# A hybrid decoder layer on eight cores: two zero fills of the set-up go from ScalarE to GpSimd

### What does this kernel compute?

```python
h = layer_norm(x, ln_in_g, ln_in_b)
z = h @ w_in
y_s5 = s5_mixer(z[..., :512], ...)      # bu = u @ bbar ; h_t = abar h_(t-1) + bu ; y = Re(c h) + d u ; GELU, GLU
y_lru = rglru_mixer(z[..., 512:1024], z[..., 1024:], ...)
y = concatenate([rms_norm(y_s5, g_s5), rms_norm(y_lru, g_lru)])
h = layer_norm(ALPHA * h + y @ w_mix_out, ln1_g, ln1_b)
h = layer_norm(ALPHA * h + memory_cross_attention(h, layer_norm(mem), w_q, w_k, w_v, w_o), ln2_g, ln2_b)
h = layer_norm(ALPHA * h + square(relu(h @ w_ff1)) @ w_ff2, ln3_g, ln3_b)

# in s5_mixer, of 32 groups with 64 complex states and 16 channels each
abar = exp(dt * (a_re + i a_im))
bbar = (abar - 1) / a * b
```

### What does the change do?

The two fills are issued by GpSimd as memsets, as the first instructions of its program and ahead of its waits for the inputs. ScalarE's two fills, the helper that made them, and the one-column `zero` tile they read are gone. The semaphore `su_z`, on which the block copies wait, is now raised by the memsets.

```diff
-    zero = ar.new("zero", [128, 1], F32)
...
-        DVE.memset(ones_ln[:], 1.0 / 1024.0)
-        DVE.memset(zero[:], 0.0).then_inc(S["consts"], 1)
+        DVE.memset(ones_ln[:], 1.0 / 1024.0).then_inc(S["consts"], 1)
...
         ACT.activation(at["irho"], at["are"], AF.Exp, scale=-8.0).then_inc(S["su_act"], 1)
-        ACT.wait_ge(S["consts"], 1)
-        act_zero(Gall[:].rearrange("p r q h t c -> p (r q h t c)"), 8192)
         ACT.wait_ge(S["su"], at["n_red"])
...
     def act_s():
 
         yield
-        act_zero(W4F[:].rearrange("p q h r s -> p (q h r s)"), 8192)
         yield
         act_setup_powers()
...
-    def act_zero(out, n):
-        ACT.activation(out, zero[:].to_broadcast([128, n]), AF.Copy).then_inc(S["su_z"], 1)
...
     def pool_program():
...
+        POOL.memset(Gall[:], 0.0).then_inc(S["su_z"], 1)
+        POOL.memset(W4F[:], 0.0).then_inc(S["su_z"], 1)
         POOL.wait_ge(S["d_bsl"], 16)
         POOL.wait_ge(S["d_csl"], 16)
         POOL.wait_ge(S["d_xt0"], 16)
```

### What did one profiled run look like?

The page is one execution under the profiler, slowest core; times in us unless marked ns, Lnnn a source line. Parts: engine busy times, 40 slices in busy tenths (PEclk is TensorE's granted clock), DMA queues, the critical chain, the costliest instruction groups (busy, mean ns, idle before and its releaser), DMA issues.

```text
span 1960.6 us, 30081 instructions; the slowest of 8 cores (1950.0 to 1960.6 us)
## 1 busy us (share of the span) xinstructions
PE 1733.0 (88%) x9340; PEld 811.5 (41%) x9340; DVE 1421.2 (72%) x2486; ACT 1061.5 (54%) x1730; POOL 159.2 (8%) x293
## 2 busy tenths in 40 slices
PE   3948774699699999999999999999899999999996
PEld 1733232244344444444444454344444443444442
DVE  6786658865778687776887788768886797664444
ACT  6755454654356556556466555654655565344332
POOL 0220011002200011001100110010100010000000
PEclk9869997899899999999999999999999999999998
DMA  8677875578988755466646664565547653634351
GB/s 169 183 204 151 214 247 163 150 227 228 244 202 272 240 203 191 151 210 230 227 172 215 225 220 169 176 231 207 191 132 265 205 200 145 230 117 169 129 193 65
DMA packets 84665, 380.39 MB, mean 194 GB/s; under 512 B 10272, under 2 KB 22816, under 8 KB 50080
## 3 DMA queue, kind: packets, MB, share of 16 engines
q1 hardware_dynamic: 71328, 336.78, 50.0%
q0 software_dynamic: 13184, 41.70, 11.9%
HBM read 330.99 MB, written 70.25 MB: 205 GB/s over the span
## 4 chain that ended last, share of the span: by engine, by line
PE 61%; DVE 18%; issue 8%; DMA 7%; ACT 5%; DVEq 0%; POOL 0%; SPq 0%; ACTq 0%; POOLq 0%
PE bank L509 24%; PE bank L743 11%; PE bank L490 5%; PE bank L491 4%; PE bank L670 3%; PE bank L718 3%; PE bank L373 2%; DVE R L1029 2%; DMA bf_ff2a<-ring 1%; DVE R L1019 1%; PE bank L453 1%; PE bank L558 1%; DVE xc L1053 1%; PE bank L422 1%; DMA sc_a<-ST 1%
## 5 line engine op out<-in xcount | busy, mean ns | idle before, releaser
L509 PE MATMUL bank<-h2b,ring 128*128 128x512 bf16 x1920 | 430.4, 381 | 15.2 <-ACT rl L1686 9.7
L743 PE MATMUL bank<-ffb,ring 128*128 128x512 bf16 x1536 | 339.8, 379 | 3.5 <-DVE R L1321 2.4
L509 PEld LDWEIGHTS bank<-h2b,ring 128*128 128x128 bf16 x1920 | 186.5, 98 | 242.2 <-issue 28.1
L1308 DVE TENSOR_TENSOR ffb<-rl 128x512 bf16<-128x512 f32 x256 | 171.3, 689 | 152.1 <-ACT rl L1686 150.4
L1686 ACT ACTIVATE rl<-bank 128x512 f32<-128x512 f32 x256 | 148.0, 593 | 175.8 <-PE bank L509 134.0
L743 PEld LDWEIGHTS bank<-ffb,ring 128*128 128x128 bf16 x1536 | 149.0, 98 | 182.2 <-issue 5.3
L1630 ACT ACTIVATE bb<-R,avec 128x512 bf16<-128x512 f32 x128 | 85.2, 713 | 128.7 <-DVE R L1246 128.6
L509 PE MATMUL bank<-hb,ring 128*128 128x512 bf16 x640 | 141.5, 379 | 4.5 <-ACT UG L1566 2.4
L1246 DVE SCALAR_TENSOR_TENSOR R<-R,avec,bank 128x512 f32<-128x512 f32 x128 | 92.0, 743 | 46.1 <-PE bank L509 17.0
L1771 POOL DMA_DIRECT2D U<-UG x128 | 69.4, 552 | 663.1 <-ACT UG L1559 661.2
L1649 ACT ACTIVATE P<-bank,s_max 128x256 bf16<-128x256 f32 x128 | 59.2, 472 | 90.1 <-DVE s_max L1257 90.0
(11 more groups left out here) (280 smaller groups left out, 3039.3 us busy)
## 6 DMA issues: line engine op xcount, KB each, us to landing
ring<-bf_ff1a SPq DMA_DIRECT2D x28, 1024.0 KB, 5.1
ring<-bf_ff2a SPq DMA_DIRECT2D x28, 1024.0 KB, 6.4
ring<-bf_ff1b SPq DMA_DIRECT2D x28, 1024.0 KB, 7.0
ring<-bf_ff2b SPq DMA_DIRECT2D x28, 1024.0 KB, 4.9
ring<-sc_c SPq DMA_DIRECT2D x28, 896.0 KB, 6.1
ring<-bf_in SPq DMA_DIRECT2D x21, 1024.0 KB, 8.3
xt<-xT SPq DMA_DIRECT2D x16, 1024.0 KB, 7.6
sc_z<-xt SPq DMA_DIRECT2D x8, 2048.0 KB, 12.1
```

Of the source, the lines that this page charges most:

```text
L509: ins = PE.matmul(b[:], w[:, m % 4, kt, :], rhs(kt), start=kt == 0, stop=kt == 7)
L743: ins = PE.matmul(b[:], w[:, m % 2, kt, :], ffb[:, kt, :], start=kt == 0, stop=kt == 15)
L1308: DVE.tensor_tensor(out=ffb[:, m, :], in0=rl[m % 2][:], in1=rl[m % 2][:], op=ALU.mult).then_inc(S["ffb"], 1)
```

### How fast was the old version?

| what | value |
|---|---|
| median of 3 runs | 1966.34 us (1965.61 to 1966.51) |
| span of the profiled execution, slowest core | 1960.6 us (1950.0 to 1960.6 over the cores) |
| TensorE busy | 1733.0 us, 88% |
| VectorE busy | 1421.2 us, 72% |
| ScalarE busy | 1061.5 us, 54% |
| GpSimd busy | 159.2 us, 8% |
| chain that ended last | TensorE 61%, VectorE 18%, issue 8%, DMA 7%, ScalarE 5% |

### Faster or slower?

Change in run time: +0.26%.

The changed kernel is slower by about a quarter of a per cent. In the first comparison the medians were 1971.17 us against 1965.75 us (20 runs each), the ratio 1.0026, 95% interval 1.0019 to 1.0033. On a second chip it was 1.0023 (1.0014 to 1.0033).

A forecast was written before the change was run, and what follows sets the result against it. The prediction took TensorE to bound the kernel over the span, with layer norm and set-up powers setting the pace in the first 40 us. Gain and cost summed as 0 - 0 = 0, giving 1966.5 us, range 1963 to 1984 us.

The forecast's parts named there:

- within 0.2%: The forecast's likeliest case for the whole kernel: time within 0.2% of the kernel before, chance 0.62.
- the case that had 0.30: The forecast's case that the whole kernel becomes slower by over 0.2%, chance 0.30.
- ScalarE's 14.0 us lie off the path: Set-up on ScalarE: two fills of 7.01 us each go, but about 0 of the 14.0 us lies on the path.
- The memsets take 14.0 us from 1.2 us on, at ScalarE's rate: Start of GpSimd's program: two memsets at 0.86 ns an element end at 15 us, hidden under the wait for inputs.
- The casting loads are not late: GpSimd's loads after the memsets: first still issued at 18.11 us, landing near 35.1 us, 1 us before TensorE's first projection matmul.
- until 17.43 us: GpSimd before its first casting load: claimed idle until 17.43 us, with the load issued at 18.11 us.
- its 8.5 us for loads behind memsets of half the rate: GpSimd's casting loads: if memsets took half of 50 us, ending at 26 us, loads go 8.5 us late; about 1974 us.
- The sum is 0 - 0: Whole kernel: nothing gained on the path from ScalarE's removed fills, nothing lost to GpSimd's memsets, so no change.
- The strongest way to a slower kernel: GpSimd's set-up: memsets at 3.05 ns an element take 50 us, loads start 33 us late, TensorE about 32 us; 1998 us.

### Why was the prediction right in its range and wrong in its sum?

The prediction gave 1966.5 us as the likeliest time, 1963 to 1984 us as the range, and 0.62 to "within 0.2%". The time was 1971.17 us, a ratio of 1.0026 (1.0019 to 1.0033): inside the range, but (by the middle of the interval, whose lower end is just under 0.2%) in the case that had 0.30, and by a mechanism that it did not name. That it fell inside the range is luck: the only way to a slower kernel that the prediction gave was casting loads that start late, and they did not.

**The cause.** VectorE's one-input float32 instructions of the set-up (tensor_scalar, copy) stand still while a GpSimd memset runs. The first two of the angle reduction, which brings the set-up's angles into the range of the sine, took 2.74 and 6.79 us instead of 0.18 us each, 9.2 us together, and the reduction ended at 18.4 us instead of 9.5 us. VectorE works in the order of the program, so the token sums behind the reduction came late, and with them the first layer norm, by 3.1 us on the median core. The proof is the changed kernel with only these eight instructions written in two-input forms: both memsets ran as before, the reduction ended at 9.0 us, and the ratio to the kernel before fell from 1.0023 (1.0014 to 1.0033) to 1.0004 (0.9995 to 1.0013) on the same chip. It does not come from ScalarE's missing work or from the tiles filled: with both fills left to ScalarE and two GpSimd memsets of the same size added on other tiles, the copy took 6.80 us and the first layer norm was 2.8 us late.

The Trainium skill, "SBUF — State Buffer", section "Who interferes with whom", says that VectorE and GpSimd share a pair of SBUF ports under an exclusive lock, that copy and tensor_scalar can take it in a 2-port mode, and that whoever issues first blocks the other fully. It says also that a VectorE instruction with two SBUF inputs contends with a GpSimd instruction that reads SBUF, and not with one that only writes it. The traces agree: a copy of 32 elements took 6.79 us, and two-input instructions of that size took 0.19 us while both memsets ran.

**Step by step.**

- "ScalarE's 14.0 us lie off the path": held. With both fills gone from ScalarE and the standstill avoided by the two-input forms, the kernel was no faster than before, 1.0004 (0.9995 to 1.0013). What ScalarE gained became a wait for VectorE's variance instruction: 8.04 us there instead of 4.45 us.
- "The memsets take 14.0 us from 1.2 us on, at ScalarE's rate": held, 6.92 and 6.95 us, ending at 14.87 us. The rate was taken from another engine, as the kernel before has no large memset on GpSimd, so this had luck in it. The rate of GpSimd's tensor_scalar, 3.05 ns an element, was a poor bound: the memsets ran at 0.84 ns.
- "The casting loads are not late": held. The first one went out at 17.36 us on the slowest core, released by the tokens as before. The prediction read GpSimd as idle "until 17.43 us", but that figure is the length of its wait, which ended at 18.11 us; its 8.5 us for loads behind memsets of half the rate should be about 8 us. And the loads are not what TensorE's first projection matmul waits for: before and after it waits for ScalarE's normalised tokens, and it came 3.1 us later (35.7 and 38.8 us, medians over the cores).
- "The sum is 0 - 0": this failed. It lacked what the memsets do to another engine. The prediction looked for their cost in GpSimd's own queue, where it was zero. It named as the path the set-up powers behind the token sums, but not the angle reduction ahead of the sums, which had 4 us of slack until the tokens landed. With only the fill of W4F on GpSimd and that of Gall left on ScalarE, a standstill of 2.80 us fitted into that slack, the reduction ended at 11.8 us, and the ratio was 0.9993 (0.9974 to 1.0012). With both, 9.2 us did not fit.
- The strongest way to a slower kernel, slow memsets that hold up the loads, at 1974 or 1998 us, was not the one that came: the memsets ended 2.5 us before the tokens, and the loads were on time.

**How 9.2 us became some 4 or 5.** Starts are medians over the eight cores; a mean span is the mean over the cores of many executions, with a standard error of 0.2 to 0.4 us. The reduction ended 8.9 us late. The second token sum, which had been released by the tokens at 17.1 us on the median core, could start at 19.7 us: 6.3 us of the lateness went into waits for tokens and 2.6 us remained. The sum itself took 1.63 to 2.09 us instead of 1.23 us, which brings the lateness to 3.1 us at the first variance instruction. Later it was 4.3 us at 124 us and 5.2 us near 1093 us. With 9.2 us of additional VectorE adds ahead of the reduction and no memset, 3.0 us at the variance became 3.3 and 3.7 us at those two points, and the mean span grew by 2.8 us. With the two memsets added and ScalarE's fills kept, it grew by 2.7 us. For the changed kernel it grew by 3.8 us (1962.0 against 1958.2 us), and its ratios stand for 4.5 and 5.1 us of the slowest core. So about 3 us are explained by lateness carried to the end. Where the last one or two come from is open, and they may be noise: 3.8 us is above 2.8 us by 1.0 us with a standard error of 0.6 us, from two chips, and two profiles of the same two-input kernel differed by 2.4 us in the middle, so one profile can't resolve it.

### What carries over to other kernels?

Before work is moved to GpSimd, list what VectorE issues while it runs: a copy or tensor_scalar of 16 or 32 elements a partition waited here for a memset of 8,192. "GpSimd is idle until the tokens land" is half the question; the other half is whether VectorE's instructions in that window have slack, and whether they have one input or two. Here two-input forms against a constant tile gave the same values and ran beside the memsets. A standstill of this kind is booked as busy time and as a long duration, so look for one small instruction whose time differs from its neighbours of the same shape, not at the list of waits.

### What else the runs showed

The profile's list of VectorE's waits shows nothing of the standstill. In the changed kernel, 0 to 36 us, its longest entries are these, on core 0 (us in total, times, longest):

```profile
DVE SM L866 <- ACT SM L1342: 3.4, 1, 3.4
DVE ones_ln L768 <- PEq L119: 1.2, 1, 1.2
DVE T L879 <- DVE LP L866: 0.5, 1, 0.5
```

The 4.5 and 2.3 us for which VectorE had waited for the tokens before (core 6) are gone, and the 9.2 us that took their place are in its busy time.

VectorE's own small memsets (0.07 to 0.17 us) ran beside GpSimd's first memset unhindered, float32 ones too: two of 32 elements a partition took 0.09 us in the kernel with the two-input reduction.

Two-input instructions are not always at full speed beside GpSimd either. In the same kernel, around GpSimd's casting-load issues and its tensor_scalar, which reads SBUF (timeline of all engines, 17 to 32 us), two of 16 elements took 0.55 and 0.54 us instead of 0.19 us:

```profile
20.11 0.55 DVE L870 TENSOR_TENSOR LP<-T 128x16 f32<-128x16 f32 x1
20.42 0.58 POOL L1745 DMA_DIRECT2D wab<-wab  x1
...
20.97 1.56 POOL L1747 TENSOR_SCALAR F<-F 128x512 f32<-128x512 f32 x1
21.15 0.54 DVE L870 TENSOR_TENSOR LP<-T 128x16 f32<-128x16 f32 x1
```

In the changed kernel the second token sum fell into that stretch, and GpSimd's tensor_scalar on core 0 took 2.52 us instead of 1.56 us before. The sum took 1.63 us or more on five of eight cores in the kernel delayed by additional adds, too, which has no large memset on GpSimd. No run isolates this part.
